# Softmax normalisation moved from a row broadcast after the value product into the matrix that transposes the probabilities

## The edit

The reciprocals are applied before the value product instead of after it. For each step DVE now makes `diag`, the identity with its rows scaled by the step's reciprocal row sums, and PE turns the tiles of `prob` by a matmul with `diag` in place of the transpose with the identity. What lands in PSUM is the transposed tile with each query's column already normalised. The two small matmuls with `rinv`, ACT's copy of their result and GpSimd's multiplication go away, and DVE does the split into `ah` and `al` that GpSimd did, in three stages between the low halves.

```diff
-    att_rb = at("att_rb", 203, [2, 256])
+    diag = at("diag", 203, [2, P])
...
         def turn(i, groups):
             pe.wait_ge(exp_lat, i + 1)
+            pe.wait_ge(dg_done, i + 1)
...
                 for kt in range(a, b):
-                    mm = pe.transpose(turned_of(i, r)[:, (kt - a) * P:(kt - a + 1) * P],
-                                      probs[i % 3][:, kt * P:(kt + 1) * P], ident)
+                    mm = pe.matmul(turned_of(i, r)[:, (kt - a) * P:(kt - a + 1) * P],
+                                   probs[i % 3][:, kt * P:(kt + 1) * P], diag[:, i % 2, :], start=True, stop=True)
                 mm.then_inc(t_done, 1)
...
             o = ps[7][:, 0:256]
-            if 0 in tiles:
-                pe.wait_ge(ri_done, 2 * v + 2)
-                for i in (2 * v, 2 * v + 1):
-                    pe.matmul(ps[7][0:HD, 256 + (i % 2) * P:256 + (i % 2 + 1) * P],
-                              rinv[:, i:i + 1].to_broadcast([P, HD]), ident, start=True, stop=True,
-                              skip_group_check=True)
...
             act.wait_ge(pv_done, v + 1)
             if v >= 2:
                 act.wait_ge(os_done, v - 1)
-                act.wait_ge(a_norm, v - 1)
-            nc.scalar.activation(att_rb[rows, v % 2, :], ps[7][0:HD, 256:512], ACT.Copy).then_inc(rb_done, 1)
...
+        def diagonal(i):
+            dve.wait_ge(ri_done, i + 1)
+            if i >= 2:
+                dve.wait_ge(t_done, TG * (i - 1))
+            nc.vector.tensor_scalar(diag[:, i % 2, :], ident, rinv[:, i:i + 1], None, ALU.mult).then_inc(dg_done, 1)
+
+        def finish(v, stage):
+            hd, qb = divmod(v, Q_BLOCKS // 2)
             rows = slice(HD * (hd % 2), HD * (hd % 2) + HD)
...
+            q = slice(qb * 256, (qb + 1) * 256)
+            if stage == 0:
+                dve.wait_ge(ot_done, v + 1)
+                nc.vector.tensor_tensor(att_t[rows, 1, v % 2, :], ps[7][0:HD, 0:256],
+                                        att_t[0:HD, 0, v % 2, :], ALU.add).then_inc(os_done, 1)
+            elif stage == 1:
+                dve.wait_ge(os_done, v + 1)
+                nc.vector.tensor_copy(ah[rows, hd // 2, q], att_t[rows, 1, v % 2, :]).then_inc(a_hi, 1)
+            else:
+                dve.wait_ge(a_hi, v + 1)
+                nc.vector.tensor_tensor(al[rows, hd // 2, q], att_t[rows, 1, v % 2, :],
+                                        ah[rows, hd // 2, q].bitcast(F32), ALU.subtract).then_inc(a_lo, 1)
...
             for r in range(TG):
                 if 2 <= i < N_STEP + 2:
                     low(i - 2, r)
-                if r == 0 and i >= 6 and i % 2 == 0:
-                    finish((i - 6) // 2)
-
-    def att_pool(pool):
...
+                if r == 0 and before:
+                    diagonal(i - 1)
+                if i >= 6 and i % 2 == 0:
+                    finish((i - 6) // 2, r)
```

More of the change, by code:

```diff
@@ L1316, in build @@
     N_K_LO = sum(qk_copies)
-    s_lat, s_ctx, mx_done, nm_done, exp_lat, exp_ctx, rt_done, ri_done = (
-        sem(n) for n in ("s_lat", "s_ctx", "mx_done", "nm_done", "exp_lat", "exp_ctx", "rt_done", "ri_done"))
-    rb_done, a_norm = sem("rb_done"), sem("a_norm")
+    s_lat, s_ctx, mx_done, nm_done, exp_lat, exp_ctx, rt_done, ri_done, dg_done = (
+        sem(n) for n in ("s_lat", "s_ctx", "mx_done", "nm_done", "exp_lat", "exp_ctx", "rt_done", "ri_done", "dg_done"))
     t_done, p_hi, p_lo, pv_done = (sem(n) for n in ("t_done", "p_hi", "p_lo", "pv_done"))
@@ L1378, in values @@
             o = ps[7][:, 0:256]
-            if 0 in tiles:
-                pe.wait_ge(ri_done, 2 * v + 2)
-                for i in (2 * v, 2 * v + 1):
-                    pe.matmul(ps[7][0:HD, 256 + (i % 2) * P:256 + (i % 2 + 1) * P],
-                              rinv[:, i:i + 1].to_broadcast([P, HD]), ident, start=True, stop=True,
-                              skip_group_check=True)
             for kt in tiles:
                 w = vv[:, kt, kv, :, :].rearrange("p a d -> p (a d)")
-                pe.matmul(o, w, pth[:, v % 2, kt, :], start=(kt == 0), stop=False, skip_group_check=True)
-                mm = pe.matmul(o, w, ptl[:, v % 2, kt, :], start=False, stop=(kt == K_TILES - 1),
-                               skip_group_check=True)
+                pe.matmul(o, w, pth[:, v % 2, kt, :], start=(kt == 0), stop=False)
+                mm = pe.matmul(o, w, ptl[:, v % 2, kt, :], start=False, stop=(kt == K_TILES - 1))
             if K_TILES - 1 in tiles:
@@ L1431, in fold @@
         def fold(v):
-            hd = 2 * v // Q_BLOCKS
-            rows = slice(HD * (hd % 2), HD * (hd % 2) + HD)
             act.wait_ge(pv_done, v + 1)
@@ L1481, in inverse @@
             nc.vector.reciprocal(rinv[:, i:i + 1], rtot[:, i:i + 1]).then_inc(ri_done, 1)
-        def finish(v):
-            hd = 2 * v // Q_BLOCKS
-            rows = slice(HD * (hd % 2), HD * (hd % 2) + HD)
[L1486 to L1491, removed]
+        def diagonal(i):
[5 more added lines that the diff above has]
+            hd, qb = divmod(v, Q_BLOCKS // 2)
+            rows = slice(HD * (hd % 2), HD * (hd % 2) + HD)
+            q = slice(qb * 256, (qb + 1) * 256)
[10 more added lines that the diff above has]
+                                        ah[rows, hd // 2, q].bitcast(F32), ALU.subtract).then_inc(a_lo, 1)
         for i in range(N_STEP + 5):
@@ L1691, in _ @@
         result_pe(pe, lambda pe, i: pe.wait_ge(norm3.scaled, norm3.u0 + KT * (1 + i // 4)) if i % 4 == 0 else None)
-    @block.gpsimd
-    def _(pool):
-        att_pool(pool)
     @block.vector
```

## The computation

```python
def one_block(qi):
    s = jnp.einsum('bkgqd,bksd->bkgqs', qi, kt).astype(jnp.float32) * scale
    p = jax.nn.softmax(s, axis=-1).astype(vt.dtype)
    return jnp.einsum('bkgqs,bksd->bkgqd', p, vt)
```

## Where the time went without the edit

| | before |
|---|---|
| time, median of 3 runs | 3149.24 us (3147.33 to 3150.45) |
| the profiled execution's own time | 3149.24 us |
| its span in the trace | 3147.5 us |
| mean granted TensorE clock | 0.953 |
| PE busy, of the span | 2921.0 us (93%) |
| DVE busy | 1526.4 us (48%) |
| ACT busy | 579.6 us (18%) |
| POOL busy | 59.5 us (2%) |

### One profiled run, no edit

The page is one execution under the profiler, slowest core; times in us unless marked ns, Lnnn a source line. Parts: engine busy times, 40 slices in busy tenths (PEclk is TensorE's granted clock), DMA queues, the critical chain, the costliest instruction groups (busy, mean ns, idle before and its releaser), DMA issues.

```text
span 3147.5 us, 35597 instructions
## 1 busy us (share of the span) xinstructions
PE 2921.0 (93%) x14162; PEld 2316.6 (74%) x14162; DVE 1526.4 (48%) x2413; ACT 579.6 (18%) x1055; POOL 59.5 (2%) x100
## 2 busy tenths in 40 slices
PE   8999999999999899999956769998988999999997
PEld 2588888888888587887255547777766888888885
DVE  5444444444444611111786488885535444444445
ACT  3200000000000411112322457771021000000002
POOL 0000000000000000000000002220000000000000
PEclk9999999999999899999966679999999999999999
DMA  8411111111110211232300100003311111111111
GB/s 290 148 41 38 36 40 40 33 40 40 35 38 27 81 35 47 91 99 99 120 1 1 40 1 1 1 1 125 129 34 34 53 47 47 47 47 47 53 47 55
DMA packets 188564, 175.23 MB, mean 56 GB/s; under 512 B 5773, under 2 KB 147258, under 8 KB 188346
## 3 DMA queue, kind: packets, MB, share of 16 engines
q1 hardware_dynamic: 182714, 163.50, 16.7%
q10 hardware_dynamic: 5760, 10.49, 0.9%
HBM read 155.10 MB, written 18.87 MB: 55 GB/s over the span
## 4 chain that ended last, share of the span: by engine, by line
PE 36%; DVE 8%; ACT 4%; issue 2%; DMA 0%; ACTq 0%; DVEq 0%
PE psum L192 9%; PE psum L194 9%; PE psum L193 9%; DVE ptl L1471 1%; ACT pth L1428 1%; PE psum L1369 1%; PE psum L991 1%; ACT prob L1418 1%; DVE scores L1076 1%; PE psum L1387 1%; PE psum L988 1%; PE psum L1388 1%; PE psum L1382 1%; PE psum L1206 1%; PE psum L400 1%
## 5 line engine op out<-in xcount | busy, mean ns | idle before, releaser
L192 PE MATMUL psum<-nh,wh 128*128 128x512 f32 (+2 forms) x1688 | 612.9, 363 | 0.0
L193 PE MATMUL psum<-nl,wh 128*128 128x512 f32 (+2 forms) x1688 | 612.5, 363 | 0.0
L194 PE MATMUL psum<-nh,wl 128*128 128x512 f32 (+2 forms) x1688 | 612.0, 363 | 0.0
L173 DVE CAST wh<-raw 128x1024 fp32r<-128x1024 f32 x183 | 125.7, 687 | 745.4 <-PE psum L194 724.3
L603 DVE SCALAR_TENSOR_TENSOR h<-psum,gates,h 128x512 f32<-128x512 f32 (+1 forms) x440 | 298.3, 696 | 161.4 <-PE psum L194 158.1
L192 PEld LDWEIGHTS psum<-nh,wh 128*128 128x128 f32 (+1 forms) x1688 | 317.0, 188 | 51.4
L194 PEld LDWEIGHTS psum<-nh,wl 128*128 128x128 f32 (+1 forms) x1688 | 316.7, 188 | 51.3
L193 PEld LDWEIGHTS psum<-nl,wh 128*128 128x128 f32 (+1 forms) x1688 | 316.9, 188 | 50.7
L192 PE MATMUL psum<-hidh,wh 128*128 128x512 f32 (+1 forms) x880 | 325.6, 370 | 8.3 <-DVE hidl L587 8.3
L193 PE MATMUL psum<-hidl,wh 128*128 128x512 f32 (+1 forms) x880 | 324.8, 369 | 0.0
L194 PE MATMUL psum<-hidh,wl 128*128 128x512 f32 (+1 forms) x880 | 323.8, 368 | 0.0
(11 more groups left out here) (216 smaller groups left out, 3452.6 us busy)
## 6 DMA issues: line engine op xcount, KB each, us to landing
raw<-in_w_ffn_up_dram SPq DMA_DIRECT2D x88, 512.0 KB, 3.8
mod_raw<-in_w_mod_dram SPq DMA_DIRECT2D x24, 1024.0 KB, 5.0
raw<-in_w_ffn_down_dram SPq DMA_DIRECT2D x44, 512.0 KB, 3.7
raw<-in_w_in_dram SPq DMA_DIRECT2D x34, 512.0 KB, 3.8
mod_raw_late<-in_w_mod_dram SPq DMA_DIRECT2D x12, 1024.0 KB, 5.0
gates_saved<-staged ACTq DMA_DIRECT2D x40, 256.0 KB, 2.0
merge_gate<-gates_saved SPq DMA_DIRECT2D x8, 1024.0 KB, 5.0
x_rows<-in_x_dram SPq DMA_DIRECT2D x8, 512.0 KB, 6.8
```

Source lines behind the costliest of these rows:

```text
L173: nc.vector.tensor_copy(wh[:, par, 0:n], raw[:, par, 0:n]).then_inc(panel_split, 1)
L192: pe.matmul(o, hi_w, hi_x, start=first, stop=False)
L193: pe.matmul(o, hi_w, lo_x, start=False, stop=False)
L194: return pe.matmul(o, lo_w, hi_x, start=False, stop=last)
```

## On the chip

Change in run time: +0.64%.

| | before | after |
|---|---|---|
| time, median | 3148.28 us (3144.81 to 3150.45, 4 runs) | 3168.69 us (3167.70 to 3169.66, 4 runs) |
| ratio to before | | 1.0064, 95% interval 1.0051 to 1.0077 |
| the profiled span | 3147.5 us | 3170.5 us |
| PE busy in the span | 2921.0 us | 2967.2 us |
| POOL busy | 59.5 us | 0.2 us |

What follows compares the result with a forecast made beforehand. TensorE was taken to set the attention stage's pace (busy 256 of 286 us): 90 us of added records less 19 us of removed products gave +71 us, less 12 us of gap, for 3207 us, range 3174 to 3248.

Steps and rivals of the forecast that it cites:

- Two records for each tile, 1280 in all: Attention stage on TensorE: the 640 one-record transposes become float32 matmuls of two records each, 1280 records.
- The price of a record: Turned tiles on TensorE: 0.12 us a pass, twenty passes 2.4 us a step against 0.99, adding 90 us over 64 steps.
- The gap on TensorE that the longer turn fills: TensorE's 28.1 us gap ahead of the transposes, put down to VectorE's low halves: 12 us of it taken back.
- ScalarE's copies off the path: ScalarE in the attention stage: it loses copies, which were claimed to be off the path; no size given.
- The products with the reciprocals: The 64 small products with rinv on TensorE, 128 records: their removal gives back 19 us.
- VectorE off the path: Attention stage: even a fifth more on VectorE's 232 us stays below TensorE's new 325 us or so.
- The wait for the diagonal: TensorE's wait for VectorE's diagonal should hide, as it is made after a low half needed earlier in the step.
- GpSimd's last operations at the end of the stage: End of the attention stage: of GpSimd's operations only the last pair's ended the stage, about 1 us.

## Review

### Why the prediction had the side right and the size wrong

The change made the kernel 20 us slower because every turned tile now takes two matmul records on TensorE where the transpose took one. Put into the old kernel by itself, the plain matmul cost 37.7 us (3186.5 for 3148.8 us). Leaving the small products with the reciprocals out of the old kernel, in all pairs but the first, saved 22.3 us (3126.5 us). Together that is +15.4 us of the 20.4 us measured; about 7 us come from the split of the result that VectorE took over, so the three add up to 2 us too much. With the transpose put back into the new kernel, which then leaves the normalisation out, and all else as changed, it took 3140.8 us, less than the old one.

- **Two records for each tile, 1280 in all: right.** The trace of the new kernel has 1280 of them, and this is why the side came out.
- **The price of a record: too high, a term that failed by 17 us.** The forecast took 0.12 us, between the transpose's 0.099 us and the 0.145 us of the small products. Sixteen in a row took 1.70 us, 0.106 us each. A step's turn thus grew from 0.95 us to 2.09 us by the starts (the mean from 1880 to 2080 us), or 73 us over 64 steps, where 90 us were forecast. The 0.145 us came from a run of only four records; that the change from and to the products around them has a large share in it is likely, but no run shows it. Nor does a run separate what in a record sets the 0.106 us, its weight load or its product.
- **The gap on TensorE that the longer turn fills: the other term that failed, by 16 us.** The old kernel left TensorE idle for 28.1 us ahead of the last group of each turn, and the forecast took 12 us of that as recovered, without a working. The plain matmul alone left 2.9 us of it. The tiles are turned in groups of four, four and two, and the last group goes into the PSUM bank of the first one. For that ScalarE must copy the first group out (0.60 us) and VectorE must subtract the copy (0.69 us). TensorE fills that time with the second group and four score matmuls. By the starts it had run out of them 0.36 us too early in one step of each pair and 0.74 us in the other (means of 22 steps each, from 1880 to 2080 us). The forecast put the gap down to VectorE's low halves and called ScalarE's copies off the path. In the old kernel, though, VectorE waited for ScalarE in all 44 steps, and in the steps with 0.74 us ScalarE still had its two copies of the value product's bank ahead of the first group. ScalarE, then VectorE, in a step of the 0.74 us kind and one of the other:

```profile
1998.86 0.38 ACT L1438 ACTIVATE att_rb<-psum 64x256 f32<-64x256 f32 x1
1999.26 0.38 ACT L1439 ACTIVATE att_t<-psum 64x256 f32<-64x256 f32 x1
1999.67 1.09 ACT L1428 ACTIVATE pth<-psum 128x512 fp32r<-128x512 f32 x2
...
2004.29 1.09 ACT L1428 ACTIVATE pth<-psum 128x512 fp32r<-128x512 f32 x2 [1.17 <-PE psum L1369]
```

```profile
2000.30 0.69 DVE L1471 TENSOR_TENSOR ptl<-psum,pth 128x512 fp32r<-128x512 f32 x1 [0.32 <-ACT pth L1428]
...
2004.92 1.29 DVE L1471 TENSOR_TENSOR ptl<-psum,pth 128x512 fp32r<-128x512 f32 x2 [0.65 <-ACT pth L1428]
```

With two records a tile the second group takes 0.85 us instead of 0.40 us, within that very wait, and the first group ends 0.45 us later. ScalarE's copy of the first group began 0.70 us after the turn's first record in the old kernel's steps of the 0.36 us kind and 1.07 us after it in those of the 0.74 us kind; with the plain matmul put into that kernel it began 1.15 us after it in both, and the gap was 0.00 us in both, with all of these copies still made. For the whole change, the gap of a step was 0.54 us before and 0.10 us after, some 28 us in 64 steps. The profile's own count of what was recovered is lower (28.1 to 6.6 us), since modelled ends of matmuls reach into the gap.

- **The products with the reciprocals: too cheap, by 3 to 6 us.** Forecast at 19 us from four starts, they were worth 22.3 us. From the context score to the second value matmul, a step with them took 1.22 us and a step without them 0.44 us, which over 32 pairs makes 25 us; the products also slow their neighbours.
- **VectorE off the path: missed by about 7 us.** The wait for the diagonal is hidden, as forecast, but a sum of busy times below TensorE's does not keep VectorE off the path. In one step of each pair the last part of the split sits in VectorE's queue ahead of the next step's low halves. In all 21 such steps of the new kernel from 1880 to 2080 us VectorE came to the first low half straight from its other work, and TensorE waited 0.19 us on average. One such step:

```profile
2006.84 0.42 DVE L1491 TENSOR_TENSOR al<-att_t,ah 64x256 fp32r<-64x256 f32 x1
...
2009.08 0.16 DVE L1470 RECIPROCAL rinv<-rtot 128x1 f32<-128x1 f32 x1
2009.15 0.67 DVE L1460 TENSOR_TENSOR ptl<-psum,pth 128x512 fp32r<-128x512 f32 x1
```

With the split on GpSimd instead, TensorE was busy 159.98 of 160 us in the middle of the stage and the kernel took 3161.7 us, 7 us less.

- **GpSimd's last operations at the end of the stage, 1 us: wrong.** The merge begins when its first weight panel has been loaded and split, at 2150.34 us in the old kernel, and GpSimd's last operation there had ended at 2147.5 us. The start of the merge in the trace of the new kernel:

```profile
2172.59 0.76 PE L192 MATMUL psum<-ah,wh 128*128 128x512 f32 x1 [5.80 <-DVE wl L175]
```

In the old one it reads:

```profile
2150.34 0.77 PE L192 MATMUL psum<-ah,wh 128*128 128x512 f32 x1 [6.17 <-DVE wl L175]
```

So the main mechanism of the loss was forecast rightly, and the sum failed in its terms: 17 us on the records, 16 us on the gap and 3 to 6 us on the products, all to the same side. That is the difference between the 58 us forecast and the 20 us measured. With one of the two large terms right, the sum would still have given about 3190 us. The record price that was measured lay between the two that the forecast had worked through; the 12 us for the gap stood alone. The 7 us of VectorE's split are inside these figures, as the 0.10 us of gap that was left.

"FP8 and Floating Point Precision" of the Trainium skill, under "TensorE Precision Notes", has a true float32 product go through the array four times. The trace comes near that in cost: two records of 0.106 us for 128 columns are 1.66 ns a column, while a value matmul on rounded operands (fp32r) moves 256 columns in 0.12 us, 0.47 ns a column, so 3.5 times as much. It shows two records, and not the passes within them.

### What to carry to other kernels

Folding a scale into a transpose turned a one-record operation into a float32 matmul of two records here: count records in the trace for the same kind of operands before trading one for the other. When work is added to an engine that waits in a handshake, look at where in the wait it lands: what is added between giving a buffer away and needing it back is free up to the length of the gap (73 us of added records cost 37.7 us here), and what is removed outside that stretch is worth its full time as long as the answering engines keep up. Here they did when the small products alone were left out (22.3 us), and did not when VectorE had the new work and short turns (8 us). The removal was the better half, and the means to it cost more.

### What the runs showed of the hardware

A record's duration says little of its price. The transpose's records have a median of 273 ns and the plain matmul's 275 ns, yet back to back they cost 0.099 and 0.106 us. "TensorE: Matmul & The Clock Gate" of the Trainium skill, Part 4 on the PE-mode transpose, names about 275 ns for a 128x128 transpose in one kernel. The duration here agrees with that, while eight of these in a row took 0.79 us.

The granted clock was 1.00 in the windows of the stage for all six kernels, with PE busy from 137 to 160 of 160 us, so the differences between their steps are not the clock's.
